# A hybrid diffusion backbone on eight cores: modulations among the first rows of x, norms and the first column block among the rest, and the context chunk last in each attention head

### What is the reference?

```python
def modulation(cond_act, w, b):
    m = cond_act @ w + b
    return jnp.split(m[:, None, :], N_MOD, axis=-1)

def modulate(x, g, shift, scale):
    return rmsnorm(x, g) * (1 + scale) + shift

def short_conv_mixer(h, w_in, conv_w, w_out):
    b_gate, c_gate, xv = jnp.split(h @ w_in, 3, axis=-1)
    u = jnp.pad(c_gate * xv, ((0, 0), (pad, pad), (0, 0)))
    z = u[:, 0:S] * conv_w[0]
    for k in range(1, CONV_WIDTH):
        z = z + u[:, k:k + S] * conv_w[k]
    return (b_gate * z) @ w_out
...
    for i in range(DEPTH):
        sh1, sc1, g1, sh2, sc2, g2 = modulation(cond_lat, ada_w[i], ada_b[i])
        h_lat = modulate(x, norm1_g[i], sh1, sc1)
        h_ctx = modulate(ctx, norm1_g[i], csh1, csc1)
        # mixer i % 3: context attends to context only, latents to context and latents
        x = x + g1 * y_lat
        x = x + g2 * swiglu(modulate(x, norm2_g[i], sh2, sc2), ffn_w1[i], ffn_w3[i], ffn_w2[i])
        # the same for ctx, with its own modulation
    return rmsnorm(x, final_g)
```

### What was edited?

Each x tile that completes a chunk now puts the chunk's squares and its norm in the queues by itself. At the start, tiles 2 to 5 are each preceded by four modulation products, so all sixteen that the first norm needs come before tile 5; a new function `feed` then steps tiles and norm pieces in turn, first ahead of the convolution (tiles 6 to 9), then inside the convolution's column block 0 ahead of each chunk (tiles 10 to 17). In that block a chunk no longer asks for the norm of the chunk after it. In grouped attention the order of chunks in each head is 1, 2, 3, 4, 0, and in the feed-forward that follows it chunk 0 goes last among the chunks whose norms were not ready.

```diff
@@ gen_x
             it["b1"] = self.ps(("act", "xin", j))
+            for n, (t0, sz) in enumerate(TCH):
+                if (j + 1) * 128 == t0 + sz:
+                    for c in range(8):
+                        self.square(0, 0, n, c, "dve" if c % 2 else "act")
+                    self.spawn_norms(0, 0, [n])
             yield
+
+    def feed(self, rows, pieces):
+        for r in range(rows):
+            self.step("x")
+            for q in range(pieces // rows):
+                self.step("out")
@@ ffn
         early, late = self.split(l, 1, chunks)
+        late.sort(key=lambda n: (l, n) == (1, 0))
@@ conv, u(c, n, ws)
-            self.need_norm(l, 0, min(n + 1, 4) if (l, c) == (0, 0) else n)
+            if (l, c) == (0, 0):
+                self.feed(*((2, 2), (2, 4), (2, 2), (2, 4), (0, 0))[n])
+            self.need_norm(l, 0, n)
@@ gqa
-        self.attn(l, chunks, heads, 1.0)
+        self.attn(l, [1, 2, 3, 4, 0], heads, 1.0)
@@ build
-        for j in range(18):
-            self.step("x")
-            for n, (t0, sz) in enumerate(TCH):
-                if (j + 1) * 128 == t0 + sz:
-                    for c in range(8):
-                        self.square(0, 0, n, c, "dve" if c % 2 else "act")
-            if j >= 3:
-                self.step("mod")
+        for j in range(6):
+            for q in range(4 if j > 1 else 0):
+                self.step("mod")
+            self.feed(1, 0)
+        self.feed(2, 4)
+        self.feed(2, 6)
         self.need_mod(0, 1)
```

### Where does the old version spend its time?

How to read it: one execution, slowest core, us unless ns; L and a number is a source line. 1 busy time by engine, 2 the same in 40 slices (tenths; PEclk the granted TensorE clock), 3 DMA queues, 4 the chain that set the end, 5 groups by cost and what they waited for, 6 DMA issues and landing times.

```text
span 3957.6 us, 62557 instructions; the slowest of 8 cores (3950.4 to 3957.6 us)
## 1 busy us (share of the span) xinstructions
PE 3730.5 (94%) x23315; PEld 1911.9 (48%) x23315; DVE 1576.4 (40%) x2556; ACT 1570.7 (40%) x2252; POOL 506.2 (13%) x650
## 2 busy tenths in 40 slices
PE   5999999998989878999998999998999999999999
PEld 4454455554555554555543544543444444444446
DVE  3555232326455543323244334335233265523223
ACT  3326101028877773010275655666200152430113
POOL 1112011121000000112110000000122111201111
PEclk9999999999999989999999999999999999999999
DMA  8458265673000202656642011020467644723435
GB/s 166 43 65 85 30 65 64 73 84 34 10 12 9 23 1 30 68 61 72 78 43 20 9 14 13 9 25 1 53 76 81 66 48 46 70 22 39 40 37 118
DMA packets 469684, 188.20 MB, mean 48 GB/s; under 512 B 433168, under 2 KB 435856, under 8 KB 468880
## 3 DMA queue, kind: packets, MB, share of 16 engines
q0 software_dynamic: 460896, 161.78, 39.5%
q1 hardware_dynamic: 8496, 22.42, 1.7%
HBM read 337.51 MB, written 8.39 MB: 87 GB/s over the span
## 4 chain that ended last, share of the span: by engine, by line
PE 86%; ACT 5%; issue 3%; DVE 3%; DMA 1%; SPq 0%; DVEq 0%; ACTq 0%
PE PSA L997 32%; PE PSA L1007 16%; PE PSA L1129 7%; PE PSA L1103 6%; PE PSA L1039 6%; PE PSA L1018 5%; PE PSA L1027 3%; PE PSA L1110 2%; ACT PL L1233 2%; PE PSA L1049 2%; DMA PP<-x 1%; PE PSA L1150 1%; PE PSA L1172 1%; PE PSA L1182 1%; PE PSA L961 1%
## 5 line engine op out<-in xcount | busy, mean ns | idle before, releaser
L997 PE MATMUL PSA<-PL,WR 128*128 128x512 bf16 (+1 forms) x5760 | 1191.3, 368 | 3.8 <-ACT TF L1256 3.8
L997 PEld LDWEIGHTS PSA<-PL,WR 128*128 128x128 bf16 x5760 | 561.4, 98 | 607.7 <-issue 9.0
L1256 ACT ACTIVATE TF<-PSA 128x512 f32<-128x512 f32 (+1 forms) x396 | 226.3, 573 | 1458.6 <-PE PSA L997 1400.3
L1432 DVE TENSOR_TENSOR PL<-TF,PSA 128x512 bf16<-128x512 f32 (+1 forms) x396 | 260.4, 658 | 1034.7 <-PE PSA L997 987.7
L1007 PE MATMUL PSA<-PL,WR 128*128 128x512 bf16 (+1 forms) x3168 | 657.6, 367 | 0.0
L1306 ACT ACTIVATE PP<-PSA 128x1024 bf16<-128x1024 f32 (+1 forms) x584 | 581.6, 1017 | 187.0 <-PE PSA L1110 133.9
L1007 PEld LDWEIGHTS PSA<-PL,WR 128*128 128x128 bf16 x3168 | 306.0, 98 | 322.4
L1441 DVE SCALAR_TENSOR_TENSOR XT<-PSA,MOD,XT 128x512 f32<-128x512 f32 (+1 forms) x432 | 311.3, 721 | 331.9 <-PE PSA L1007 330.8
L914 POOL DMA_DIRECT2D WR<-ffn_w x288 | 263.7, 920 | 1029.9 <-PE PSA L997 506.0
L1129 PE MATMUL PSA<-VX,PP 128*128 128x129 bf16 x4640 | 368.4, 221 | 15.9 <-DVE OB L1541 15.0
L1103 PE MATMUL PSA<-PL 128*128 128x512 bf16 (+1 forms) x1168 | 348.0, 380 | 20.7 <-ACT PP L1306 19.2
(11 more groups left out here) (116 smaller groups left out, 2639.4 us busy)
## 6 DMA issues: line engine op xcount, KB each, us to landing
WR<-ffn_w POOLq DMA_DIRECT2D x192, 256.0 KB, 7.0
FP<-ada_w POOLq DMA_DIRECT2D x176, 256.0 KB, 5.5
WR<-ffn_w POOLq DMA_DIRECT2D x96, 224.0 KB, 4.6
WR<-conv_w_in POOLq DMA_DIRECT2D x48, 256.0 KB, 7.2
WR<-conv_w_out POOLq DMA_DIRECT2D x32, 256.0 KB, 6.6
out<-FP SPq DMA_DIRECT2D x32, 256.0 KB, 2.4
PL<-ada_w POOLq DMA_DIRECT2D x16, 256.0 KB, 27.3
VX<-x SPq DMA_DIRECT2D x8, 512.0 KB, 11.1
```

What stands on the lines that cost most here:

```text
L997: m = e.matmul(self.PS[b][:, 0:sz], wt[:, q, :], self.pl(h_base(l, 1) + q, n), start=q == 0, stop=q == 7)
L1432: e.tensor_tensor(self.pl(8 - h_base(l, 1) + it["fi"], n), self.TF[it["s1"][0]][:, 0:sz], self.PS[it["p3"][0]][:, 0:sz], ALU.mult).then_in ...
```

### What were the times without the change?

| what | value |
|---|---|
| time, median of 3 | 3959.89 us (3957.7 to 3959.92) |
| profiled execution, its own time | 3959.18 us |
| its span, slowest core | 3957.6 us |
| TensorE busy | 3730.5 us (94%) |
| VectorE busy | 1576.4 us (40%) |
| ScalarE busy | 1570.7 us (40%) |
| TensorE busy by tenths in the first two fortieths of the span | 5, 9 |
| TensorE's share of the chain that ended last | 86% |

### Did it help?

New time over old: 0.9976, so close to no change.

The changed kernel takes 3951.1 us against 3960.2 us (medians of all executions; 3950.1 against 3959.2 us over the fast ones, in which no die ran at a lower clock and from which the ratios here are taken). The ratio is 0.9976 with a 95% interval of 0.9966 to 0.9985, which on 3959.2 us is 9.5 us faster. So it is faster, but by about half of the 20 us that were forecast, and the two traces show that neither of the two terms came as forecast: the start became longer, and the attention gave back more than that. The two runs with the look-ahead back are read from their lowest times and from marks inside the trace, not from ratios, since the kernel before took 4009.9 us or more beside them.

What follows compares the result with a forecast made beforehand. The prediction took the start to be paced by transfers of weights and x, then by serial norms on ScalarE and VectorE. 3959.9 less 18 (start) less 2 (grouped attention) gave about 3940 us, range 3924 to 3956.

Steps and rivals of the forecast that it cites:

- the two terms: The forecast's two gains: 18 us from block 0 ending sooner at the start, and 2 us from grouped attention.
- after the last row only norm 4 and the last products must follow, some 24 us: Start: after x's last row, only norm 4 (14 us) and the last products (6.0 and 3.5 us) remain, some 24 us.
- the last rows come near 90 us: Start: the last transposes of x come 15 us later than the 74.5 us before, near 90 us.
- block 0 ends near 114 us: Start: the convolution's first column block ends near 114 us instead of 131.8 us, 18 us saved.
- the estimated 14: Start: squares, sum, rsqrt and planes of norm 4 take 14 us, estimated from the spacing of the chain.
- The waits for norms stall the x transposes.: Start: stalled transposes hold up x's loads, block 0 ends no earlier, attention's tail loses 8 us: 3968 us; slower, chance 0.06.
- Only the tail of attention changes; I count 2 us.: Grouped attention: a 256-column chunk ends it instead of a 512-column one; 2 us saved.
- the two long waits there: Tail of grouped attention: two waits of up to 8.3 us for transposed outputs may shrink.
- the waits for the output buffer: Grouped attention: switches between short and long chunks stay as frequent, so these 12.9 us of waits should remain.

### Why was the prediction right in direction and wrong in both terms?

**Main cause of the measured outcome.** The 9.5 us are the difference of a large gain and a loss of half its size. With the new order of chunks in attention alone the kernel is 21.8 us faster (ratio 0.9945); the new start takes 8 to 12 us of that back. In the traces (medians of the cores) grouped attention went from 465.4 to 449.6 us from its first to its last value product, the projections of the latent attention (see the last section) from 101.4 to 96.5 us, and the first output projection of layer 0, which marks the end of the start, came at 307.3 instead of 299.0 us. The forecast had 18 us of gain from the start and 2 us from attention. So the start had the wrong sign and attention eight times the forecast gain; that the kernel became faster at all, as forecast, was luck.

**The start: "after the last row only norm 4 and the last products must follow, some 24 us; the last rows come near 90 us; block 0 ends near 114 us".** Block 0 is the convolution's first column block, and norm 4 that of the last of the five chunks. This step failed in both of its terms. On the slowest core the last row is transposed at 107.8 us and block 0 ends at 142.3 us, 34.5 us later (131.8 us before). TensorE's own timeline of the changed kernel (idle before the piece in brackets; L958 transposes rows, L977 sums a norm's squares, L1034 makes products of the block):

```profile
90.97 3.57 PE L977 MATMUL PSA<-PL,CB 128*128 128x512 bf16 x8 [5.88 <-ACT PL L1230]
94.34 4.84 PE L1034 MATMUL PSA<-PL,WR 128*128 128x512 bf16 x16
99.01 1.04 PE L958 MATMUL PSA<-ident_sb,FP 128*128 128x128 f32 x8
...
107.76 1.07 PE L958 MATMUL PSA<-ident_sb,VX 128*128 128x128 f32 x8 [0.20 <-DVE FP L1488]
115.68 3.57 PE L977 MATMUL PSA<-PL,CB 128*128 128x512 bf16 x8 [6.85 <-ACT PL L1230]
...
132.72 6.09 PE L1034 MATMUL PSA<-PL,WR 128*128 128x512 bf16 x16 [7.51 <-ACT PL L1249]
```

Of the 28 us by which block 0 ended later than forecast, 18 lie before the last row's transposes. Its load would have allowed 90 us: issued at 85.2 us, it took 3.5 us to land, some 15 us later than in the kernel before. But its transposes stand in TensorE's order behind sums of squares and products of earlier chunks, and these wait for norms. The other 10 us lie in norm 4: from the last row to the products of chunk 4 it took 25 us (107.8 to 132.7 us) instead of the estimated 14, while the products took 9.5 us as forecast.

The sum took norm 4 as it was spaced in the kernel before and left out in what order ScalarE and VectorE get their pieces. The forecast never priced one line of the diff: in block 0 a chunk no longer asks for the norm of the next chunk (called the look-ahead here). In the old order all eight planes of norm n+1 were issued ahead of the products of chunk n, so ScalarE and VectorE did them in one go (5.2 us of VectorE for norm 4), in part while TensorE multiplied; it waited 4.8 us for them. Without it, six of norm 4's eight planes stand behind elementwise pieces of chunks 3 and 2, the first of which waits for a product of chunk 3 that TensorE has yet to do. The planes took from 120.8 to 131.5 us on VectorE, and TensorE waited 7.5 us for them. Norm 3 was cut in the same way, its planes stand ahead of ScalarE's copy of the last row (114.2 us), and TensorE waited 6.9 us for the squares made from it.

The runs show that the lost look-ahead is the larger part of the loss. With it put back into the changed kernel, the first output projection came at 299.1 instead of 307.3 us (medians), TensorE's waits for squares and planes fell from 22.5 to 14.3 us on the same core, and the kernel's lowest time was 3940.2 instead of 3947.6 us. Block 0 then ended 23.3 us after the last row's transposes (129.3 us against 106.0 us on that core), near the 24 us of the forecast; but those transposes came no earlier than in the change (106.1 us there), so block 0 ended as in the kernel before (131.7 and 131.6 us, medians) and not 18 us sooner. With only the modulations moved ahead (no norm piece between rows, look-ahead kept) the kernel was at 0.9954 of the time before. With all rows put ahead of the block but no look-ahead it was at 0.9979, no better than the change itself.

"PSUM — Partial Sum Buffer" of the Trainium skill, section "Engine vs sequencer instructions", says that the queues of ScalarE and VectorE are strict first in, first out. The trace agrees: VectorE stands 2.28 us idle up to 124.35 us for the block's piece, while six of norm 4's planes, whose x and reciprocal root are there, come after it in the order.

**"The waits for norms stall the x transposes."** This was the forecast's stated way to a slower kernel, and it came true for the start, in which block 0 ended 8 us later (medians 139.9 and 131.6 us). The transposes were stalled, as the timeline above shows. The loads were held up with them (their queue waited 72.0 us for transposes, 51.7 us before), but they were not what ended last: all of x had landed by 89 us, some 19 us before the last transposes. Moving the modulations ahead costs 2 to 4 us by itself, the lost look-ahead about 8 us (307.3 against 299.1 us at the first output projection).

**"Only the tail of attention changes; I count 2 us."** The tail was the part that did not change: the two long waits there were 16.3 us and are 15.8 us. The gain came inside the heads, where I saw none, because I looked only at the waits for the output buffer (12.9 and 11.5 us). In odd heads the context chunk's output, ready after the first pair of key tiles, was projected in eight pieces between the pieces that make the next head's queries. Both use the same two PSUM banks, and the projection waited for ScalarE to read the queries' sums: 9.7 us in 18 waits. With the context chunk last these waits are 1.4 us in 6. Holding that output back in the kernel before, with the old order, cut them to 2.1 us and the attention from 465.4 to 453.2 us; the new order gave 449.6 us. So working off the context's output later explains some 12 of the 15.8 us within attention. That the waits for the shared banks are the mechanism of all 12 is not shown: with the output held back the queries' own waits for the same reciprocal roots rose from 1.2 to 5.7 us, and the stretch behind attention, up to the next down projections, grew from 163.9 to 170.8 us, which the new order did not do (164.0 us).

The section "Optimization Strategy" of the Trainium skill's "Perfetto Trace Analysis" says that kernels with several regimes may gain by interleaving them. The traces here agree only with the order right, and only for the stage: with the look-ahead kept and all rows ahead of the block, block 0 ended at 125.3 us, against 129.4 to 131.6 us without interleaving and 139.9 us with the interleaving of this change (medians of the cores). That the whole kernel gains by it no run shows.

### What carries over to other kernels?

When independent work is threaded between steps of another stage, write down each engine's own order and look for a piece that is ready but stands behind one that waits for an engine that waits for it; a look-ahead of one chunk is such an order, and a diff that drops it deserves its own term in the sum. When two side streams share a small ring of PSUM banks, look at which of them becomes ready while the other is being issued, and put the one with no hurry later; then look at where its work lands. Putting the context chunk last shortened attention by 15.8 us and the stretch behind it stayed as it was; holding back only its output shortened attention by 12.2 us and lengthened that stretch by 6.9 us.

### What did the runs show that I had not expected?

The projection phase of the latent attention (last down projection of the layer before to its first key or query product) was shortened by the change, though its pieces are planned in the same order: 101.4 to 102.1 us on the cores before, 96.5 us after. It does not take the new order of chunks: with only the context's output held back it was 96.5 to 98.6 us. The granted clock of TensorE differs. Before, in this phase:

```profile
2021.00:2040.00 19.00, 14.65 (x61) 6.08 (x59) 9.65 (x16) 17.25 (x29) 0.87 (x1) 0.91 0.31 28
2100.00:2124.00 24.00, 20.64 (x95) 9.45 (x94) 7.13 (x12) 14.93 (x27) 2.86 (x4) 0.93 0.23 17
```

After:

```profile
2013.00:2032.00 19.00, 14.44 (x66) 6.02 (x65) 9.56 (x16) 17.25 (x29) 0.87 (x1) 1.00 0.30 28
2092.00:2111.00 19.00, 18.14 (x88) 8.47 (x89) 7.68 (x13) 13.24 (x25) 2.41 (x4) 1.00 0.29 22
```

The third column from the right is the clock, as a share of full speed (the mean over the stretch of its two levels, 1.2 and 2.4 GHz): it is below 1 in the first and the last of five stretches of the phase before, and 1.00 in the same two after (of the others, one shows 0.83 in both kernels, and one 0.91 after alone). But the clock is the smaller part: over the five stretches TensorE was busy for 84.3 us before and 82.7 us after, and idle for 18.7 us before and 15.3 us after; one wait for ScalarE fell from 3.1 to 0.6 us. What tips these was not tried, so this part of the gain, about 5 us, has a place and no settled cause.

In the start the clock, too, was lower behind a wait. In the changed kernel the sum of eight squares behind a wait of 6.85 us took 3.57 us; in the run with the rows ahead the same eight products, right behind others, took 1.74 us. From 100 to 110 us, where TensorE was busy for 8.2 us, the granted clock of the changed kernel was 1.00; in the next ten, which hold most of that wait and the sum, it was 0.52, nearly all of it at the lower level of 1.2 GHz:

```profile
110.00:120.00 10.00, 4.32 (x11) 1.58 (x12) 6.20 (x11) 6.25 (x10) 0.00 (x0) 0.52 0.00 0
```
